# Attention of a decoder step: another order of the same instructions

## The edit

Only numbers of the list scheduler change: the durations of three kinds of TensorE pieces and of the prompt's scores, the price of a change between tile shapes on TensorE, the due position of nearly every kind relative to its step, how far ahead of the soonest start a piece may be picked, and the weights for the spread of the prompt's work, for a change of tile shape and for a late start. The emitting code and the instructions stay.

```diff
-PIECE_COST = {"turn_k": 0.436, "keep_k": (0.72, 0.62), "score": 0.858, "maximum": 0.93, "exps": 0.95, "turn_p": 0.436,
-              "keep_p": 0.82, "times_v": 0.858, "keep_o": 0.3, "gap": 0.8, "weigh": 0.25, "sum": 1.9, "add": 0.38,
+PIECE_COST = {"turn_k": 0.446, "keep_k": (0.72, 0.62), "score": 0.875, "maximum": 0.93, "exps": 0.95, "turn_p": 0.446,
+              "keep_p": 0.82, "times_v": 0.885, "keep_o": 0.3, "gap": 0.8, "weigh": 0.25, "sum": 1.9, "add": 0.38,
...
-AHEAD = {"turn_k": -1.01, "keep_k": -2.16, "score": 0.18, "maximum": 0.13, "exps": 0.74, "turn_p": 0.51,
-         "keep_p": -0.66, "times_v": 1.2, "keep_o": 1.74, "gap": 0.94, "weigh": 1.83, "sum": 2.04, "add": 1.51,
-         "p_score": -2.05, "p_maximum": -1.37, "p_exps": -4.25, "p_gap": -1.6, "p_weigh": -0.71, "p_rows": -0.7,
-         "combine": 2.27, "turn_a": 0.05, "keep_a": -1.58, "p_values": -1.23, "p_keep_o": 0.92}
-LOOK = {"PE": 0, "ACT": 0.076, "DVE": 0.159}
-HEAD_WEIGHT, SPREAD, SWITCH, LATE = 3.57, 0.592, 0.43, 0.95
+AHEAD = {"turn_k": -1.01, "keep_k": -2.34, "score": 0.19, "maximum": -1.08, "exps": 0.0, "turn_p": 1.02,
+         "keep_p": -2.02, "times_v": 3.07, "keep_o": 3.27, "gap": 0.36, "weigh": 0.91, "sum": 1.29, "add": 3.13,
+         "p_score": -1.7, "p_maximum": -2.41, "p_exps": -5.72, "p_gap": -0.59, "p_weigh": -1.15, "p_rows": -0.1,
+         "combine": 2.78, "turn_a": -1.35, "keep_a": -1.13, "p_values": -0.39, "p_keep_o": 1.15}
+LOOK = {"PE": 0.009, "ACT": 0, "DVE": 0.424}
+HEAD_WEIGHT, SPREAD, SWITCH, LATE = 2.44, 0.563, 0.37, 1.41
...
-        piece(("p_score", g, c), due, *before, cost=wd / 600 + 0.005)
+        piece(("p_score", g, c), due, *before, cost=wd / 600 + 0.09)
...
-            cost += 0.094 if TILED.get(what[0], 0) != tiling else 0
+            cost += 0.11 if TILED.get(what[0], 0) != tiling else 0
```

## The program it belongs to

```python
def diff_attn_prompt(q, k, v, lam):              # blocks of 128 queries, causal
    def block(args):
        sc = jnp.einsum('bqhmd,bkhmd->bhmqk', qi, k) * scale
        sc = jnp.where(kpos[None, :] <= qpos[:, None], sc, NEG)
        p = jax.nn.softmax(sc, axis=-1)
        a = (p[:, :, 0] - lam * p[:, :, 1])
        return jnp.einsum('bhqk,bkhe->bqhe', a, v)
...
def diff_attn_sample(q, k_new, v_new, k_past, v_past, lam):
    s_past = jnp.einsum('bqhmd,bkhmd->bhmqk', q, k_past) * scale
    ...
    p = jax.nn.softmax(jnp.concatenate([s_past, s_new], axis=-1), axis=-1)
    a = (p[:, :, 0] - lam * p[:, :, 1])
    return (jnp.einsum('bhqk,bkhe->bqhe', a[..., :n_past], v_past)
            + jnp.einsum('bhqk,bkhe->bqhe', a[..., n_past:], v_new))
```

## Baseline

| | |
|---|---|
| median of 3 runs | 3191.66 us (3190.53 to 3197.08) |
| the profiled execution | 3193.67 us, span 3192.1 us |
| TensorE busy (PE) | 2847.3 us, 89% of the span |
| VectorE busy (DVE) | 1258.9 us, 39% |
| ScalarE busy (ACT) | 921.4 us, 29% |
| GpSimd busy (POOL) | 443.1 us, 14% |
| DMA, mean over the span | 215 GB/s |

### One profiled run, no edit

One profiled execution on the slowest core, in us unless ns is written; L12 is line 12 of the kernel. 1 busy time (PEld: TensorE's weight loads), 2 busy tenths in 40 slices (PEclk: granted clock), 3 DMA queues, 4 the chain that ended last, 5 costly groups with the idle time before them and its releaser, 6 DMA issues. The chain is left out here.

```text
span 3192.1 us, 53908 instructions
## 1 busy us (share of the span) xinstructions
PE 2847.3 (89%) x17499; PEld 1452.0 (45%) x17499; DVE 1258.9 (39%) x2627; ACT 921.4 (29%) x2039; POOL 443.1 (14%) x780
## 2 busy tenths in 40 slices
PE   4999999996999999999996999269999999999930
PEld 1444444444666666666663555133333333333310
DVE  2333333325777777767763555610000000000019
ACT  0222222223666666666650111001110111111114
POOL 0000000001323332322320110000000000000015
PEclk8999999997999999999997999569999999999975
DMA  8322211106989888888865553069998676566659
GB/s 280 119 93 93 92 41 43 41 32 215 358 308 328 314 278 317 301 279 303 275 232 171 188 181 115 15 237 328 325 340 289 226 261 227 197 214 204 221 188 350
DMA packets 278951, 687.84 MB, mean 215 GB/s; under 512 B 29151, under 2 KB 30559, under 8 KB 278615
## 3 DMA queue, kind: packets, MB, share of 16 engines
q1 hardware_dynamic: 208558, 455.20, 42.0%
q0 software_dynamic: 64656, 219.07, 19.0%
q10 hardware_dynamic: 5528, 11.02, 1.0%
HBM read 604.28 MB, written 80.90 MB: 215 GB/s over the span
## 5 line engine op out<-in xcount | busy, mean ns | idle before, releaser
L472 PE MATMUL z<-w_in_sb,hT 128*128 128x512 f32 (+1 forms) x1360 | 600.2, 595 | 0.6 <-ACT hT L519 0.6
L472 PEld LDWEIGHTS z<-w_in_sb,hT 128*128 128x128 f32 (+1 forms) x1360 | 248.9, 187 | 303.4 <-issue 303.2
L1065 POOL DMA_DIRECT2D v_ring<-cache_v x512 | 277.1, 542 | 657.5 <-PE ps_o L1175 476.8
L2139 PE MATMUL e_gu<-wg,xT 128*64 128x512 f32 x1312 | 293.8, 601 | 14.4 <-DMA wg<-w_exp_gate 13.7
L2167 PE MATMUL e_y<-wd,ehT 128*64 128x512 f32 x1312 | 294.0, 601 | 13.3 <-DMA wd<-w_exp_down 13.3
L2139 PE MATMUL e_gu<-wu,xT 128*64 128x512 f32 x1312 | 293.3, 600 | 8.4 <-DMA wu<-w_exp_up 8.4
L1145 PE MATMUL ps_turned<-ident,k_ring 128*128 128x128 f32 x2048 | 278.3, 279 | 1.1 <-ACT kTs L1250 0.8
L1145 PEld LDWEIGHTS ps_turned<-ident,k_ring 128*128 128x128 f32 x2048 | 226.5, 142 | 73.7 <-issue 63.8
L2210 DVE TENSOR_TENSOR hh<-e_gu,sg 128x512 f32<-128x512 f32 x41 | 28.3, 691 | 583.2 <-PE e_gu L2139 583.2
L1250 ACT ACTIVATE kTs<-ps_turned 128x512 f32<-128x512 f32 x384 | 219.4, 599 | 117.4 <-PE ps_turned L1145 116.2
L1278 ACT ACTIVATE p_probs<-p_scores,neg_chunk_max 128x512 f32<-128x512 f32 (+3 forms) x320 | 196.5, 622 | 57.2 <-DVE neg_chunk_max L1405 56.0
(11 more groups left out here) (330 smaller groups left out, 3194.1 us busy)
## 6 DMA issues: line engine op xcount, KB each, us to landing
v_ring<-cache_v POOLq DMA_DIRECT2D x512, 256.0 KB, 4.9
k_ring<-cache_k SPq DMA_DIRECT2D x512, 256.0 KB, 4.9
wg<-w_exp_gate SPq DMA_DIRECT2D x33, 2048.0 KB, 9.8
wu<-w_exp_up SPq DMA_DIRECT2D x33, 2048.0 KB, 11.5
wd<-w_exp_down SPq DMA_DIRECT2D x33, 2048.0 KB, 9.4
scratch_y<-y SPq DMA_DIRECT2D x41, 512.0 KB, 9.3
V<-w_ada SPq DMA_DIRECT2D x10, 2048.0 KB, 8.1
w_in_sb<-w_in SPq DMA_DIRECT2D x5, 2048.0 KB, 17.5
```

The lines of the kernel that those rows point to most:

```text
L472: last = pe.matmul(z[0:R, c, :], hT[:, k, 0:R], w[:, k, c * 512:(c + 1) * 512], start=(k == 0), stop=(k == KD - 1))
L1065: eng.dma_start(ring[:, u, j, :], cache[0, ds(page, 1)].rearrange(layout)).then_inc(arrived[u], 16)
L2139: last = pe.matmul(ps_gu[rows, n, :], xT[:, k, rows], w[:, s, k, :], start=(k == 0), stop=(k == KD - 1), skip_group_check=True)
```

## On the chip

Change in run time: -1.0%.

The kernel took 3162.34 us (median of 4 runs, 3158.09 to 3164.04) against 3192.06 us before (3190.53 to 3197.08): a ratio of 0.9900 with a 95% interval of 0.9884 to 0.9915, 29.7 us less.

A forecast was written before the change was run, and what follows sets the result against it. TensorE was taken to set the pace in attention. Less idle time (7 to 11 us), tile-shape changes (2 us of loss) and the end (0 to 2 us) summed to 7 to 8 us less: 3184 us, range 3168 to 3199 us.

The forecast's parts named there:

- What bounds the stage: Attention stage, about 765 to 1680 us: TensorE sets the pace, busy 827.65 of 850 us at clock 1.00; DMA share 0.87.
- the size of the idle time that goes: TensorE in attention, 800 to 1650 us: a third to a half of 22.35 us idle time goes, 7 to 11 us.
- Which waits go, and why: TensorE in attention: later products with V and earlier prompt exponentials fit both larger waits, 5.3 and 11.1 us.
- Changes of tile shape: Inside TensorE's busy time in attention: about 0.1 us each, some hundreds of them; 2 us of loss.
- The end: 1650 to 1700 us, last softmax chain and fixed combination: products with V held back fill a little, 0 to 2 us.
- The way to the other side: Attention: V rings free later, GpSimd asks late, loads bunch, TensorE waits for pages; about 3200 us; slower by over 0.2%: 0.17.

## Afterwards

### Why the prediction was right in direction and too small in size

**The main cause.** TensorE stood still for other engines' results in many short waits, and in the new order other ready work stands in the place of most of them. The attention loop went from 921.2 to 889.6 us; of these 31.6 us, 29.8 are time beyond the shortest usual distance from a piece's start to the next one's (67.0 to 37.2 us), and the work itself with its changes of tile shape, the sum of these shortest distances, is the same to 1.8 us (854.3 and 852.5 us). And 28.2 of the 29.8 us are waits for something named: so much less time stands ahead of pieces that started within 0.3 us of the end of the last instruction or transfer that they needed (40.1 us before, almost two thirds of it behind ScalarE and the rest behind VectorE, to 11.9 us). Most of it comes from the decode stream's due positions together with the new durations and weights: with only the prompt's positions put back, the loop took 895.0 us and kept 26.2 of the 31.6 us. The one number that was tested by itself is the due position of the decode products with V, moved from 1.2 to 3.07 steps behind. Put back alone in the changed kernel it cost 16.8 us of the loop (906.4 us), and the prompt's scores, which it does not touch, waited 10.1 us again instead of 2.4.

What it does can be read from the traces. In the middle case a product with V now starts 3.9 us after its inputs are there (probabilities copied, page landed), against 1.0 us before; from 800 to 1600 us at least one such product was ready and not yet started for 57% of the time, against 22% before and 14% with the number put back. The reserve goes and comes with that number, but it is not all: moved alone in the kernel before, the number gave almost the same reserve (54%), and only 8.1 us of the loop.

**What bounds the stage** was right: TensorE at full clock, 97% busy in the steady part, with the DMA engines at a share of 0.87 behind it.

**The step that failed: the size of the idle time that goes.** The prediction took 22.35 us of idle time between 800 and 1650 us as the ceiling of this term and let a third to a half of it go, 7 to 11 us. The share and the ceiling were both too small; measured, this term is 29.8 us. Between 800 and 1600 us idle time fell from 21.32 to 2.62 us, almost nine tenths of it. And the ceiling was none: over the whole loop visible idle time fell by 19.6 us (30.1 to 10.5), while busy time fell by another 12.0 us (891.13 to 879.14) for the same 9,696 instructions at a mean clock of 0.99 in both; 10.2 us of that are waits. Part of a wait hides in the length that the profile gives an instruction: a turn is shown 0.63 to 0.66 us long, though the next piece usually starts some 0.5 us behind its start. So a product that started 1.54 us behind a turn, about 1.0 us late, was shown with 0.92 us of idle time, and a wait of 0.1 us there would not show at all.

The Trainium skill, "Perfetto Trace Analysis", section "Tensor Engine Instruction (MATMUL, LD_WEIGHTS)", says that the end of a TensorE instruction in a profile is computed from its size and an SBUF delay and not observed. The traces fit this: 12.0 us of busy time vanished with no instruction removed.

**Which waits go, and why** was half right. The prediction named the prompt's scores waiting for exponentials (11.1 us) and the products waiting for copied probabilities (5.3 us); after the change the profile shows 2.4 us and none. But it laid the first to the prompt's exponentials being due earlier. With the prompt's new positions alone that wait was still 6.5 us, other waits took its place, and the loop gained 1.3 us. The decode products, which it did not connect with this wait, do as much: with their number alone moved in the kernel before, it fell to 6.1 us. In the changed kernel they do more: with all the prompt's positions put back it was 3.5 us, with the products put back 10.1 us.

**Changes of tile shape** were put at 2 us of loss. The list makes 602 instead of 593. Over the eight traces the sum of shortest distances rises from 850.4 us with 564 changes to 859.5 us with 648, an estimated 0.11 us for each, so this term is about 1 us of loss; the whole sum fell by 1.8 us all the same. The term decided other orders: the products held back alone took 13.4 us of waits away, while the sum of shortest distances rose by 5.2 us with 55 more changes. The Trainium skill, "TensorEngine Tiling (Array Packing)", section "Key Properties", says that a change of tiling mode drains TensorE. The traces agree that changes cost time, by the 0.11 us above; that a drain takes it, no run shows.

**The end** was put at 0 to 2 us: the stretch from the last product of the loop to the output projection went from 31.1 to 29.2 us. The waits inside the loop after 1600 us gave 4.7 us more (7.6 to 2.9).

**The way to the other side** did not come about. GpSimd's wait behind the products did grow, from 476.8 to 530.1 us, and for 24 of the 128 products, against 5, the page came later than the copied probabilities. But the products stood late enough: TensorE waited for no page of V, and for a page of keys once, 1.3 us.

**What the sum left out** is that the parts do not add. Durations and weights alone gave 5.4 us of the loop, all positions alone 12.4 us, both together 31.6 us; the medians of the total, 9.2, 9.7 and 29.7 us less, say the same. Of the 19.2 us by which positions alone fall short, 7.6 us are waits after 1600 us: there the decode stream ended 12.4 us ahead of the prompt stream, whose last group then had nothing to fill its waits. Which of the durations, pick distances and weights mends that was not separated.

### What to carry to other kernels

Where each engine runs its pieces in a fixed order and several streams share it, try letting a piece that nobody waits for soon fall behind its inputs, as far as the rings allow: here the reserve filled waits of the other stream too, while positions moved for the sake of one wait mostly moved the wait. Judge the room on TensorE by the distances from start to start and not by idle time, and count what a new order adds in changes of tile shape. Try positions together with durations and weights, and look at how the streams end; tried one at a time, each part looked small here.

### What the runs showed that was not expected

- Of the 29.8 us of waits that went, the profile had shown 19.6 us as idle time of TensorE; 10.2 us had been counted as busy.
- The same instructions outside the attention loop took 2264.5 to 2274.5 us in eight traces, with no change there: effects of a few us can't be read from one total.
- Holding the products with V back lets GpSimd's loads of V be asked for later, yet the steady part moved more bytes per second (317 against 307 GB/s at DMA shares of 0.91 and 0.88; the same pages go by in a shorter loop), and no product waited for its page.
